# A third guessed expert, and two alternating homes for one expert's gate and up slabs

## The edit

The gate and up slabs of a pair's first item no longer have one slot. They go to ring slots 4 and 5 in pairs of even number and to two places in the arena behind the work area in pairs of odd number, by a register made of the pair's number. For that the first slab of pair q+1 is asked for one pair earlier, behind the second slab of pair q. A third expert is guessed (the third best bias score, made different from the first two); its gate and up slabs are asked for when the mixer's matmuls are done, ahead of the route. Its down slab still comes with its pair. The routing tables move to the end of the arena, where the attention bias lives later; the bias is therefore fetched by SyncE after layer 0's experts. Layer 1's fold and guess move on VectorE into layer 0's expert phase, behind the first selects. For the attention's first slab ScalarE waits for four more uses, those of slot 5's new content.

```diff
+PLACE = {J_MOE0: ((0, 2), (1, 3), (4, 5)), J_MOE1: ((2, 0), (3, 1), (4, 5))}
...
+        with nc.sbuf_tensor("four_slots", [P, 4, SLOT], F32):
+            with nc.sbuf_tensor("reach_gate", [P, 2 * SLOT + C_WORK + SLOT], F32) as reach_gate:
+                pass
...
-        top[0] = work
+        top[0] = work + 2 * SLOT
...
+        def two_homes(eng, kind, q):
+
+            away = 2 * SLOT + C_WORK
+            at = (q & 1) * away
+            if not isinstance(q, int):
+                at = eng.snap(at, min_val=0, max_val=away)
+            return (reach_gate, reach_up)[kind][:, bass.ds(at, SLOT)]
...
+            def ahead(L, base, before, q, kind, expert):
+
+                j = slab_at(base, kind, 0)
+                home = two_homes(sp, kind, q)
+                sp.lower_ap_dma(home)
+                sp.wait_ge(w_full[j % RING], (q + before) * 16 + 16 * (j // RING))
+                fetch(L, expert, kind, home, w_full[j % RING])
 
             def load_moe(L, base, before):
 
                 sp.wait_ge(moe[L]["first"], L + 1)
-                guess = first_two(sp, L)
-                for kind in range(3):
-                    load_kind(L, base, before, guess, kind, first=True)
+                guess = guesses(sp, L, 3)
+                first_pair(L, base, before, guess)
+                sp.wait_ge(mix_mm, 2 * TB * (L + 1))
+                for kind in range(2):
+                    ahead(L, base, before, 1, kind, guess[2])
                 sp.wait_ge(moe[L]["route"], L + 1)
                 further = further_pairs(sp, L)
...
+                def rest_of_pair(q, two, next_first=None, edge=None):
+                    for kind in range(2):
+                        slab_of_pair(L, base, before, q, kind, 1, two[1], halves=edge == "first")
+                        if next_first is not None:
+                            ahead(L, base, before, q + 1, kind, next_first)
+                    for e in range(2):
+                        slab_of_pair(L, base, before, q, 2, e, two[e], halves=edge == "last")
...
-            def expert_in(base, q, before, first, out_bank, halves, between=None):
-
+            def expert_in(base, q, before, kind, out_bank, halves, between=None):
+
+                home = two_homes(pe, kind, q)
                 for k in range(KD):
...
-                        last = mm(bank[out_bank][64 * e:64 * e + 64, :], exT[:, k, 64 * e:64 * e + 64],
-                                  wide(base + first + e)[:, k, :], start=k == 0, stop=k == KD - 1)
+                        w = wide(j)[:, k, :] if e else home[:, k * 512:(k + 1) * 512]
+                        last = mm(bank[out_bank][64 * e:64 * e + 64, :], exT[:, k, 64 * e:64 * e + 64], w,
+                                  start=k == 0, stop=k == KD - 1)
...
                 select(m, of_pair(rank_item, 1))
+                if L == 0:
+                    fold_router(1)
+                    likely_experts(1)
                 with dve.Fori(0, further) as q:
```

More of the change, by code:

```diff
@@ L46 @@
 NSPLIT = 3
+C_WORK = 8146
 WARM = 15
@@ L84, in program @@
         arena_words = 28400
+        with nc.sbuf_tensor("four_slots", [P, 4, SLOT], F32):
+            with nc.sbuf_tensor("reach_gate", [P, 2 * SLOT + C_WORK + SLOT], F32) as reach_gate:
+                pass
+        with nc.sbuf_tensor("five_slots", [P, 5, SLOT], F32):
+            with nc.sbuf_tensor("reach_up", [P, SLOT + C_WORK + 2 * SLOT], F32) as reach_up:
+                pass
         with nc.sbuf_tensor("split_ring", [P, RING, SLOT], F32R) as split_ring:
@@ L174, in program @@
         gate_item = take(TB * NITEM).rearrange("p (t i) -> p t i", t=TB)
+        lnst = take(64)
+        top[0] = max(top[0], arena_words - 4096)
+        routing_at = top[0]
         tables = take(2 * TB * CAND).rearrange("p (a t c) -> p a t c", a=2, t=TB)
@@ L178, in program @@
         rt = take(1400)
-        lnst = take(64)
         moe_top = top[0]
+        assert work == C_WORK and moe_top <= arena_words - 1600 and routing_at >= arena_words - 4096
         selT = split_arena[:, selT_at:selT_at + S]
@@ L195, in program @@
         take(KD * S)
+        lnst2 = take(64)
         scb = take(2 * 384).rearrange("p (b c) -> p b c", b=2)
@@ L198, in program @@
         am = take(12 * 32).rearrange("p (a q h) -> p a q h", a=12, q=2)
-        lnst2 = take(64)
         aT_high = split_arena[:, top[0]:top[0] + KD * S].rearrange("p (k s) -> p k s", k=KD)
@@ L205, in program @@
         oT_low = split_arena[:, kT_at:kT_at + KD * S].rearrange("p (k s) -> p k s", k=KD)
-        assert top[0] <= arena_words - 4096 and moe_top <= arena_words - 4096
+        assert top[0] <= arena_words - 4096
         small = ctx.enter_context(nc.sbuf_tensor("small", [P, 2, NITEM + 1], mybir.dt.int32))
         idx = ctx.enter_context(nc.sbuf_tensor("idx", [P, 32], mybir.dt.uint32))
-        first = ctx.enter_context(nc.sbuf_tensor("first", [P, 2, 2], mybir.dt.int32))
+        first = ctx.enter_context(nc.sbuf_tensor("first", [P, 2, 4], mybir.dt.int32))
         decays = [arena[:, hT_at:hT_at + KD * S], dec_flat]
@@ L216, in program @@
         acs_rows = sq[0:NH, 0:S]
-        shifted = cbm_flat[:, 0:KD * RC].rearrange("p (k c) -> p k c", k=KD)
+        shifted = [a.rearrange("p (k c) -> p k c", k=KD)
+                   for a in (cbm_flat[:, 0:KD * RC], arena[:, arena_words - 1600:arena_words - 1600 + KD * RC])]
         bp = dec_flat[0:32, 0:384 * 2 + AH]
@@ L312, in further_pairs, with guesses, slab_at @@
             return eng.value_load(small[0:1, L, NITEM:NITEM + 1], min_val=3, max_val=NITEM // 2 - 3)
-        def first_two(eng, L):
-            return [eng.value_load(first[0:1, L, i:i + 1], min_val=0, max_val=E - 1) for i in range(2)]
+        def guesses(eng, L, n):
+            return [eng.value_load(first[0:1, L, i:i + 1], min_val=0, max_val=E - 1) for i in range(n)]
+        def slab_at(base, kind, e):
+            return base + PLACE[base][kind][e]
+        def two_homes(eng, kind, q):
[4 more added lines that the diff above has]
+            return (reach_gate, reach_up)[kind][:, bass.ds(at, SLOT)]
         def split_low(eng, unit, i, done):
@@ L336, in load, with fetch, first_pair @@
                 sp.dma_start(shape(j), src).then_inc(w_full[j % RING], 16)
-            def load_kind(L, base, q, experts, kind, halves=False, first=False):
+            def fetch(L, expert, kind, home, done, here=slice(0, SLOT)):
                 w = (gate_w, up_w, down_w)[kind]
+                sp.dma_start(home, w[L, bass.ds(expert, 1), :, here].rearrange("e p x -> p (e x)")).then_inc(done, 16)
+            def first_pair(L, base, before, experts):
+                for j, kind, e in sorted((slab_at(base, kind, e), kind, e) for kind in range(3) for e in range(2)):
+                    sp.wait_ge(w_used, before * 12 + 2 * (j - RING + 1))
+                    home = two_homes(sp, kind, 0) if e == 0 and kind < 2 else ring[:, j % RING, :]
+                    fetch(L, experts[e], kind, home, w_full[j % RING])
@@ L341, in load_kind, with slab_of_pair @@
+            def slab_of_pair(L, base, before, q, kind, e, expert, halves=False):
+                j = slab_at(base, kind, e)
                 for half in range(2 if halves else 1):
                     here = slice(half * SLOT // 2, (half + 1) * SLOT // 2) if halves else slice(0, SLOT)
[L343 to L349, removed]
+                    last_half = half if halves else 1
+                    sp.wait_ge(w_used, (q + before) * 12 + (2 * (base - RING) + 4 * kind + 2 * last_half + e + 1))
+                    fetch(L, expert, kind, ring[:, j % RING, here], (w_second if half else w_full)[j % RING], here)
@@ L357, in load_moe @@
                 sp.wait_ge(moe[L]["route"], L + 1)
                 further = further_pairs(sp, L)
[L360 to L366, removed]
-                with sp.Fori(1, further - 1) as p:
-                    e = experts(p)
-                    for kind in range(3):
-                        load_kind(L, base, p + (before + 1), e, kind)
@@ L371, in load_moe, with expert @@
-                last = experts(further - 1)
-                for kind in range(3):
-                    load_kind(L, base, further + before, last, kind, halves=kind == 2)
+                def expert(i):
+                    return sp.value_load(small[0:1, L, i], min_val=0, max_val=E - 1)
+                def rest_of_pair(q, two, next_first=None, edge=None):
[5 more added lines that the diff above has]
+                        slab_of_pair(L, base, before, q, 2, e, two[e], halves=edge == "last")
@@ L374, in load_moe @@
+                rest_of_pair(1, [expert(slice(2, 3)), expert(slice(3, 4))], expert(slice(4, 5)), "first")
+                with sp.Fori(1, further - 1) as p:
+                    rest_of_pair(p + 1, [expert(bass.ds(p * 2 + (2 + i), 1)) for i in range(2)],
+                                 expert(bass.ds(p * 2 + 4, 1)))
```

(65 more changed lines are left out.)

## What the kernel has to compute

```python
def hier_moe(h, group_w, group_b, expert_w, expert_b, gate_w, up_w, down_w):
    ...
    g_logits = (t @ group_w).astype(jnp.float32) + group_b
    g_idx = jnp.argmax(g_logits, -1)
    ...
    top_v, top_i = lax.top_k(e_sel, MOE_TOP_K)
    top_p = jax.nn.softmax(top_v, -1) * g_val
    ...
    for g in range(MOE_GROUPS):
        hid = jax.nn.silu(jnp.einsum('nd,edf->nef', t, gate_w[g])) * jnp.einsum('nd,edf->nef', t, up_w[g])
        out = out + jnp.einsum('nef,efd->nd', hid * gates[:, g, :, None].astype(hid.dtype), down_w[g])
    return out.reshape(bsz, s, d).astype(h.dtype)
...
for i in range(DEPTH):
    ...
    h = layer_norm(DN_ALPHA * h + mix, ln_g[i, 0], ln_b[i, 0])
    ffn = hier_moe(h, ...)
    h = layer_norm(DN_ALPHA * h + ffn, ln_g[i, 1], ln_b[i, 1])
```

## The kernel as it stood

| | before |
|---|---|
| time, median of 3 | 1283.92 us (1283.83 to 1284.01) |
| profiled execution | 1285.53 us, span 1283.4 us, granted clock 0.988 |
| TensorE busy | 1242.9 us, 97% |
| VectorE, ScalarE, GpSimd busy | 459.5, 339.5, 226.4 us |
| DMA | 427.08 MB, mean 333 GB/s; 427 to 430 GB/s in most slices of the expert layers |
| gate and up matmuls (L693) | 440.2 us, x1856 |
| down matmuls (L751) | 206.0 us, x928 |
| SyncE waiting for the guess or the route (L312) | 48.8 us in 2 waits |

### Its profile

How to read it: one execution, slowest core, us unless ns; L and a number is a source line. 1 busy time by engine, 2 the same in 40 slices (tenths; PEclk the granted TensorE clock), 3 DMA queues, 4 the chain that set the end, 5 groups by cost and what they waited for, 6 DMA issues and landing times.

```text
span 1283.4 us, 16959 instructions
## 1 busy us (share of the span) xinstructions
PE 1242.9 (97%) x6566; PEld 739.6 (58%) x6566; DVE 459.5 (36%) x870; ACT 339.5 (26%) x576; POOL 226.4 (18%) x119
## 2 busy tenths in 40 slices
PE   9989999999999999999999899999999999999995
PEld 6888877654445554444454497876444454444452
DVE  3665775422222222222222414465232222222224
ACT  3568974121111111111111345431111111111110
POOL 1337787300000000000000386413000000000000
PEclk9899999999999999999999999999999999999998
DMA  9523456769999999999999633066899999999993
GB/s 374 174 100 107 188 198 262 294 261 405 428 428 429 428 429 427 430 427 429 428 428 427 277 132 131 28 241 256 316 429 429 428 427 429 427 430 427 431 425 141
DMA packets 33862, 427.08 MB, mean 333 GB/s; under 512 B 3760, under 2 KB 3920, under 8 KB 6560
## 3 DMA queue, kind: packets, MB, share of 16 engines
q1 hardware_dynamic: 30816, 414.01, 77.3%
q10 hardware_dynamic: 2240, 9.66, 1.9%
q0 software_dynamic: 768, 2.88, 1.1%
HBM read 424.67 MB, written 1.87 MB: 332 GB/s over the span
## 4 chain that ended last, share of the span: by engine, by line
PE 89%; DVE 5%; ACT 2%; POOL 2%; issue 1%; ACTq 0%; DVEq 0%
PE bank L693 34%; PE bank L751 16%; PE bank L679 8%; PE bank L474 4%; PE bank L844 4%; PE bank L740 3%; PE bank L656 2%; PE bank L741 2%; PE bank L906 2%; PE bank L842 2%; POOL split_ring L417 2%; PE bank L601 1%; PE bank L553 1%; PE bank L453 1%; PE bank L582 1%
## 5 line engine op out<-in xcount | busy, mean ns | idle before, releaser
L693 PE MATMUL bank<-ring,arena 128*64 128x512 f32 x1856 | 440.2, 595 | 0.0
L693 PEld LDWEIGHTS bank<-ring,arena 128*64 128x64 f32 x1856 | 169.1, 137 | 247.8 <-issue 212.5
L417 POOL TENSOR_TENSOR split_ring<-ring,split_ring 128x1024 fp32r<-128x1024 f32 x56 | 139.3, 2513 | 510.5 <-ACT split_ring L410 509.4
L751 PE MATMUL bank<-ring,arena 128*64 128x512 f32 x928 | 206.0, 596 | 1.7 <-DVE arena L1567 1.7
L1583 DVE TENSOR_TENSOR arena<-arena,bank 128x512 f32<-128x512 f32 x116 | 72.3, 682 | 181.0 <-PE bank L741 181.0
L751 PEld LDWEIGHTS bank<-ring,arena 128*64 128x64 f32 x928 | 64.0, 137 | 120.8 <-issue 117.6
L679 PE MATMUL bank<-arena 128*128 128x128 f32 x928 | 115.4, 278 | 0.0
L679 PEld LDWEIGHTS bank<-arena 128*128 128x128 f32 x928 | 108.4, 192 | 1.0 <-issue 1.0
L1221 ACT ACTIVATE split_arena<-bank,arena 128x512 fp32r<-128x512 f32 x58 | 39.8, 687 | 229.9 <-PE bank L751 229.9
L1576 DVE SCALAR_TENSOR_TENSOR split_arena<-bank,arena,split_arena 128x512 fp32r<-128x512 f32 x58 | 43.5, 751 | 148.7 <-ACT split_arena L1221 148.7
L1563 DVE TENSOR_TENSOR arena<-arena,bank 128x512 f32<-128x512 f32 x29 | 20.0, 689 | 190.4 <-PE bank L693 190.4
(11 more groups left out here) (262 smaller groups left out, 1236.0 us busy)
## 6 DMA issues: line engine op xcount, KB each, us to landing
ring<-in_gate_w SPq DMA_DIRECT2D x54, 2048.0 KB, 18.0
ring<-in_up_w SPq DMA_DIRECT2D x54, 2048.0 KB, 18.1
ring<-in_down_w SPq DMA_DIRECT2D x54, 2048.0 KB, 15.3
ring<-in_in_w SPq DMA_DIRECT2D x9, 2048.0 KB, 16.3
ring<-in_out_w SPq DMA_DIRECT2D x4, 2048.0 KB, 8.5
ring<-in_gate_w SPq DMA_DIRECT2D x8, 1024.0 KB, 7.0
ring<-in_up_w SPq DMA_DIRECT2D x8, 1024.0 KB, 10.8
ring<-in_down_w SPq DMA_DIRECT2D x8, 1024.0 KB, 18.0
```

The costliest lines, as they stand in the source:

```text
L417: unit.tensor_tensor(split_ring[:, j % RING, here], ring[:, j % RING, here], split_ring[:, (j + 1) % RING, here], ALU.subtract).then_inc(d ...
L693: last = mm(bank[out_bank][64 * e:64 * e + 64, :], exT[:, k, 64 * e:64 * e + 64], wide(base + first + e)[:, k, :], start=k == 0, stop=k == ...
L751: last = mm(bank[5 + c][64 * e:64 * e + 64, :], hidT[:, k, 64 * e:64 * e + 64], by_columns_down(base + 4 + e)[:, c, k, :], start=k == 0, s ...
```

## Timing with the edit

Faster: a run takes 0.98% less time than it did.

The changed kernel takes 1271.22 us (1270.93 to 1271.95) against 1283.88 us of the kernel before on the same chip: ratio 0.9902, 95% interval 0.9889 to 0.9915, or 12.7 us less. The profiled execution has a span of 1270.0 us against 1283.4 us, 13.4 us less, at a granted clock of 0.989 against 0.988. Both move 427.08 MB.

A forecast was written before the change was run, and what follows sets the result against it. The prediction took the weight stream to bound both expert layers: 1283.9 - 2 x 9.8 = 1264.3 us, plus about 1 us for the longer guess and extra queue instructions, gave 1265.5 us, range 1260 to 1272.

The forecast's parts named there:

- what bounds the expert layers: Both expert layers: limited by the weight stream; late pairs take 29.36 us, about 1.57 us of it waiting for slabs.
- the early slabs cost no bytes and find free time: Ahead of the route: 4.19 MB, 9.8 us of transfer, fit into unused time; no added bytes if the guess is needed.
- The rival: Gate and up matmuls: register address costs TensorE 2.2 us a pair, 64 us more against 29 us waits, about 1317 us; slower 0.09.
- about 1 us had been added: Layer 0's first pair and the queues: about 1 us more for the longer guess on VectorE and extra instructions.
- each layer should end up to 9.8 us earlier: Both expert layers: the stream stays saturated after the early slabs, so each layer gains up to 9.8 us.
- the moved fold and the bias load lie beside the critical work: Work moved by the change: fold and bias load lie beside the critical work; no gain in the sum.

## Looking back

### Why the prediction came near in time and was wrong in its reasons

The main cause: of the 13.4 us by which the profiled span fell, 7.4 us come from two small pieces of work moved out of the Mamba phase, and 6.0 us from the two slabs fetched ahead in each expert layer, which had been priced at 19.6 us. That the measured 1271.2 us lies in the forecast range of 1260 to 1272 us, around 1265.5 us, is luck: one part was priced 13.6 us too high and another, of 7.4 us, at nothing, and the two errors have opposite signs.

**Right: what bounds the expert layers.** Before the change a pair of items takes 27.79 us while its slabs are there and 29.36 us once they are not, the time that 12.58 MB take at 428 GB/s. After it the same two periods stand in the chain. TensorE's busy share says nothing of this: it is 97% before and after. The Trainium skill, page "Perfetto Trace Analysis", section "Identifying the Most-Contended Engine", says that the busy share of matmuls is no good measure of how close TensorE is to its roofline; this trace agrees: before the change TensorE counts as busy for 30.00 of the 30 us from 300 us, where the slabs are there, and for 30.00 of the 30 us from 500 us, where it waits for them.

**Right: the early slabs cost no bytes and find free time.** Both kernels move 427.08 MB, and the stretches ahead of the route rose from 0.62 and 0.58 of the DMA engines' time to 0.94 and 0.79. Layer 1's stream ended 9.5 us earlier within its layer, nearly the 9.8 us that two slabs take. The rival, that a register address on half of the gate and up matmuls would slow TensorE, fell: gate and up stages that don't wait take 6.87 and 7.02 us in both kernels. (Its price of 2.2 us a pair stands on no run, and its sum, 1283.9 + 64 - 29, makes 1319 us, not the 1317 us that were named.) Nor did the work that moved onto VectorE hold up layer 0's first pair, for which, with the extra instructions on the queues, about 1 us had been added: from the first residual sum to the first down stage it took 41.78 us before and 41.79 us after.

**Wrong: "each layer should end up to 9.8 us earlier".** The forecast had the two slabs that move ahead of the route, 9.8 us of transfer, end each layer 9.8 us earlier, since the stream stays saturated. The layers gained 2.67 and 3.33 us. The step took the lead of the stream for a lead of every slab in it. The early slabs are the next pair's first gate and up; the change keeps that lead by asking for them, in every pair, ahead of the pair's own down slabs. Gate and up slabs then come two slabs sooner, but by the time a pair's down slabs have landed the stream has moved everything up to them and two slabs of the next pair as well, which makes up exactly for the two moved early. Down slabs land no sooner than before. They bound nothing before: an up stage (7.02 us) and the work behind it (4.83 us between up and down) left 11.85 us, where the next two slabs take 9.8 us. These 2 us of slack, and the 1.6 us of waits that the last pair no longer has, could be won; as an estimate from those rows 3.6 us, measured 2.7 and 3.3 us. After that the wait only has another name: no gate or up waits, and from 443 to 678 us each down stage of layer 0 starts about 1.6 us late, at a period of 29.38 us. Two runs show it from both sides. With the early slabs of the third guess asked for only after the route, the kernel took 1282.3 us, and the layers took 5.8 and 6.6 us more than with the change, and 3.1 and 3.3 us more than before it: the early slabs are worth more than the change shows, and the order of the stream costs it. With the two slabs asked for behind the down slabs from the ninth pair on, layer 0 took 2.5 us less than with the change, its down stages stopped waiting, and the kernel took 1268.0 us; layer 1 took only 0.3 us less, so how much a better order would give there is open.

The rest of the lead was of no use to anyone: the last pair has no following pair, so the stream moves only four slabs in that period: in layer 1 all have landed near 1240 us, 7 us before the down stage at 1247.5 us that needs the last of them, and the DMA engines stand still while TensorE works on for more than 15 us.

**Wrong: "the moved fold and the bias load lie beside the critical work".** The sum put these two moves out of the Mamba phase at nothing. The guess of layer 1's experts stood in the chain of waits before from 79.5 to 83.7 us, on VectorE between two convolutions that TensorE waited for. TensorE stood idle for 3.50 us, and the granted clock of the work behind the gap was down to 0.50 of full speed, the lower of its two levels, so that 24 matmuls took 4.21 us in place of 3.08 us: together 4.6 us. With fold and guess moved alone that part of the Mamba phase (63 to 126 us) shrank from 62.85 to 58.08 us, by 4.8 us, and the kernel took 1279.8 us against 1284.3 us. GpSimd spent 2.58 us on issuing the four bias fetches, between parts of a weight split that TensorE waited for; with that alone moved, the stretch from 126 to 240 us shrank by 2.6 us, and the kernel took 1282.3 us. Both were to be read in the chain before; the prediction gives no row of the Mamba phase and no reason for putting the two moves at nothing.

### What to carry to other kernels

A slab fetched early helps only what it comes before in the queue: count, for each consumer, the bytes that have to land before its own, before and after the change, and take the smallest gain among them. A lead is worth its full time only if the last consumer can still use it. When a change moves "small" work out of the way as a side effect, follow the chain of waits through the place it leaves; two moves worth 4.8 and 2.6 us weighed more here than 8 MB of earlier transfers.

### What the runs showed of the hardware that was not expected

- A VectorE operation on one element per partition with two SBUF operands took 1.97 us in place of 0.16 us: it began 0.05 us after a 2.00 us GpSimd operation that reads SBUF and ended with it. The run with only the bias moved has the same pair, 1.97 us beside a GpSimd operation from 78.78 us on. The Trainium skill, page "SBUF — State Buffer", section "Who interferes with whom", says that a VectorE instruction with two SBUF inputs contends with a GpSimd instruction that reads SBUF, and calls the shared port pair an exclusive lock; both traces agree. It was nearly half of the 4.2 us that the guess took in the chain.
- A gap of 3.50 us in TensorE's work cost more than itself: at its end the granted clock was at 0.50 for some 3 us, 1.2 in place of 2.4 GHz, and 24 matmuls took 4.21 us where 24 ahead of the gap took 3.08 us. The run with only the bias moved shows the same gap of 3.50 us and 4.41 us for the 24 matmuls behind it.
- Matmuls that take their moving operand through a register address cost the same as fixed ones: 6.87 us for a gate stage of 32 in both kernels.
- One core drew 427 to 430 GB/s in most slices of the expert layers, and that rate set the period of a pair, 29.36 us before the change and 29.38 us after it.
